# A mixture-of-experts stage on TensorE: one column group per expert, split final sums, and discarded passes

### What is the reference?

```python
# hierarchical_moe: each token goes to 2 of 32 experts (FF = 256)
combine = jnp.sum(jax.nn.one_hot(e_idx, N_EXPERTS, dtype=f32) * w_sel[..., None], axis=-2)
def expert(acc, inp):
    wg, wu, wd, c = inp
    hid = jax.nn.silu(h @ wg) * (h @ wu)
    return acc + (hid @ wd) * c[..., None].astype(h.dtype), None
# in the block
x = x + hierarchical_moe(h, ...)
return rmsnorm(x, norm_final)
```

### What does the change do?

A column group now belongs to an expert. A 2 MB transfer holds a quarter of the contraction (two of eight row tiles) for all four experts of the batch, and the four experts' sums grow side by side in one PSUM bank. The four `turn` steps are gone. The activation acts on one 128x256 tile for the batch, and two 128x128 transposes turn it. In all batches but the last the two halves of the next gather stand around that transposition. An eleventh home for left down halves takes the room of the removed tiles. In the last batch the right down half is stored as four pieces (two column quarters by two row halves, each for all four experts), is multiplied quarter by quarter, and is added to the sums in two parts of 256 columns. `stay_busy` stands at five places of the last batch, all in the down part: one ahead of the left half and one ahead of each of the four pieces of the right. The final scaling and the stores are spread over ScalarE and VectorE and two queues.

```diff
@@ -120,10 +120,11 @@
 
 
 
-BATCH_C = ["GU0.c", "GU1.c", "T0.c", "GU2.c", "T1.c", "GU3.c", "T2.c", "T3.c", "WT.c"]
+BATCH_C = ["GU.c", "HT.c", "WT.c"]
+PIECES_GU = KT // 2
 GATHER_N, DOWN_C, FINAL_C = ["G0.n", "G1.n"], ["O0.c", "O1.c"], ["NF0.c", "NF1.c"]
 SUMMED = ((0, 0), (1, 0), (0, 1), (1, 1))
-SEG = dict(first=GATHER_N, body=BATCH_C + GATHER_N + DOWN_C, last=FINAL_C + BATCH_C + DOWN_C)
+SEG = dict(first=GATHER_N, body=BATCH_C + GATHER_N + DOWN_C, last=FINAL_C + BATCH_C + DOWN_C + ["O2.c"])
 
...
+        def piece_used(r, b, i):
+
+            if i < PIECES_GU - 1:
+                return s_used, (r * NB + b) * (PIECES_GU - 1) + i + 1
+            return step_full("body", "GU.c", r, b)
 
         def rounds(eng, body):
 
...
             def reload_gu(e):
-                last = (e - NGU) // BE
...
+                            gather_part(n, t, h, o)
+
+                def gather_half(n, h):
+
+                    pe.wait_ge(s_sel, n * TT + TT)
+                    o = start(f"G{h}.n")
+                    for t in range(TT):
+                        gather_part(n, t, h, o)
 
                 def weight_transposes(n):
...
-                def gate_up(j):
-
-                    gate_up_w, _, wait, _ = weights[j]
-                    o = start(f"GU{j}.c")
-                    if seg == "last" and j in (1, 2):
-                        stay_busy(o, 2)
-                    pe.wait_ge(*wait)
-                    for kk in range(2):
-                        if j == 0:
-                            pe.wait_ge(*step_out("body", f"G{kk}.n", r, (NB - 1 if seg == "last" else b) - 1))
-                        for c in range(4):
-                            k = 4 * kk + c
-                            ins = mm(o[c * C:(c + 1) * C, :], hg[:, k, j * C:(j + 1) * C],
-                                     gate_up_w[:, k, :, :].rearrange("p w f -> p (w f)"), kk == 0, kk == 1)
-                    end(f"GU{j}.c", ins)
-
-                def turn(j):
-
-                    out(f"GU{j}.c")
-                    o = start(f"T{j}.c")
-                    for q in range(4):
-                        ins = mm(o[:, q * C:(q + 1) * C], gu_sb[:, j % 2, q * P:(q + 1) * P], fold, True, True)
-                    end(f"T{j}.c", ins)
-
-                def down(h, o=None):
-
-                    o = start(f"O{h}.c") if o is None else o
+                def gate_up():
+
+                    o = start("GU.c")
+                    for i in range(PIECES_GU):
+                        w, _, wait, _ = weights[i]
+                        pe.wait_ge(*wait)
+                        if i % 2 == 0:
+                            pe.wait_ge(*step_out("body", f"G{i // 2}.n", r, (NB - 1 if seg == "last" else b) - 1))
+                        for k in range(2):
+                            for j in range(BE):
+                                ins = mm(o[j * C:(j + 1) * C, :], hg[:, 2 * i + k, j * C:(j + 1) * C], w[:, k, j, :],
+                                         i == 0 and k == 0, i == PIECES_GU - 1 and k == 1)
+                        if i < PIECES_GU - 1:
+                            ins.then_inc(s_used, 1)
+                    end("GU.c", ins)
+
+                def turn_hidden():
+
+                    out("GU.c")
+                    o = start("HT.c")
+                    for f in range(2):
+                        ins = nc.tensor.transpose(o[:, f * P:(f + 1) * P], hid_e[:, f * P:(f + 1) * P], ident)
+                    end("HT.c", ins)
+
+                def down(h):
+
+                    o = start(f"O{h}.c")
                     for j in range(BE):
                         pe.wait_ge(*weights[j][3][h])
                     for f in range(2):
                         for j in range(BE):
-                            ins = mm(o[j * C:(j + 1) * C, :], hide[:, j, f, :],
+                            ins = mm(o[j * C:(j + 1) * C, :], hide[:, f, j * C:(j + 1) * C],
                                      weights[j][1][h][:, f, :], f == 0, f == 1)
                     end(f"O{h}.c", ins)
 
@@ -1186,22 +1200,14 @@
                     for h in range(2):
                         o = start(f"NF{h}.c")
                         end(f"NF{h}.c", mm(o[:, :], ones[0:1, :], nf[0:1, h * 512:(h + 1) * 512], True, True))
-                gate_up(0)
-                gate_up(1)
-                turn(0)
-                gate_up(2)
-                turn(1)
-                gate_up(3)
-                turn(2)
-                turn(3)
+                gate_up()
+                if seg == "body":
+                    gather_half(n + 1, 0)
+                turn_hidden()
+                if seg == "body":
+                    gather_half(n + 1, 1)
                 weight_transposes(n)
-                if seg == "body":
-                    gather(n + 1)
-                for j in range(BE):
-                    if seg == "last" and j == BE - 1:
-                        o0 = start("O0.c")
-                        stay_busy(o0, 1)
-                    out(f"T{j}.c")
+                out("HT.c")
                 if seg == "body":
                     down(0)
                     down(1)
@@ -1210,17 +1216,37 @@
                     combine(1)
                     return
 
-                def final_sum(t, h):
-                    add(2 * t + h, selWT[:, t * P:(t + 1) * P], o_sb[:, h, :], False, True).then_inc(s_sum, 1)
-                down(0, o0)
-                down(1)
+                def final_sum(t, c0, c1):
+                    return nc.tensor.matmul(bank[4 + 2 * t + c0 // 512][:, c0 % 512:c0 % 512 + c1 - c0], selWT[:, t * P:(t + 1) * P],
+                                            o_sb[:, c0 // 512, c0 % 512:c0 % 512 + c1 - c0], start=False, stop=True,
+                                            skip_group_check=True)
+
+                def down_quarter(q, spare_bank):
+
+                    o = start(f"O{1 + q}.c")
+                    for f in range(2):
+                        _, homes, _, waits = weights[2 * q + f]
+                        stay_busy(spare_bank, 1)
+                        pe.wait_ge(*waits[1])
+                        w = homes[1].rearrange("p k n -> p (k n)").rearrange("p (j n) -> p j n", j=BE)
+                        for j in range(BE):
+                            ins = mm(o[j * C:(j + 1) * C, 0:256], hide[:, f, j * C:(j + 1) * C], w[:, j, :], f == 0, f == 1)
+                    end(f"O{1 + q}.c", ins)
+
+                stay_busy(start("O1.c"), 1)
+                down(0)
                 out("WT.c")
                 out("O0.c")
-                final_sum(0, 0)
-                final_sum(1, 0)
+                final_sum(0, 0, 512).then_inc(s_sum, 1)
+                final_sum(1, 0, 512).then_inc(s_sum, 1)
+                down_quarter(0, start("O2.c"))
                 out("O1.c")
-                final_sum(0, 1)
-                final_sum(1, 1)
+                final_sum(0, 512, 768)
+                final_sum(1, 512, 768)
+                down_quarter(1, bank[place(seg, "O1.c", r, b)[0]])
+                out("O2.c")
+                final_sum(0, 768, D).then_inc(s_sum, 1)
+                final_sum(1, 768, D).then_inc(s_sum, 1)
...
-                def tanh(j):
-                    job = f"T{j}.c"
-                    act.wait_ge(*step_full(seg, job, r, b))
-                    nc.scalar.activation(th_sb[:, j, :, :].rearrange("p f s -> p (f s)"), bank[place(seg, job, r, b)[0]][:, 0:2 * C],
-                                         ACT.Tanh, scale=0.5).then_inc(s_tanh, 1)
+                def tanh():
+                    act.wait_ge(*step_full(seg, "GU.c", r, b))
+                    nc.scalar.activation(th_sb, bank[place(seg, "GU.c", r, b)[0]][:, 0:FF], ACT.Tanh, scale=0.5).then_inc(s_tanh, 1)
                 if seg == "first":
...
                         out_of(f"NF{h}.c", nf[:, h * 512:(h + 1) * 512])
-                out_of("GU1.c", gu_sb[:, 1, :])
-                tanh(0)
-                tanh(1)
-                out_of("GU3.c", gu_sb[:, 1, :])
-                tanh(2)
-                tanh(3)
-                out_of("WT.c", selWT[:, :], slice(0, S))
+                tanh()
                 if seg == "body":
                     gathered()
+                out_of("HT.c", hide.rearrange("p f s -> p (f s)"), slice(0, 2 * P))
+                out_of("WT.c", selWT[:, :], slice(0, S))
                 out_of("O0.c", o_sb[:, 0, :])
...
+                nc.scalar.activation(final[:, t, 0:512], final[:, t, 0:512], ACT.Copy, scale=st[:, 38 + t:39 + t]).then_inc(s_fq, 1)
+            for t in range(TT):
+                act.wait_ge(s_fq, t + 1)
+                act.dma_start(out[0, t * P:(t + 1) * P, 0:512], final[:, t, 0:512]).then_inc(s_out, 16)
 
...
-                def hidden(j):
-
-                    dve.wait_ge(s_tanh, n * BE + j + 1)
-                    k, _ = place(seg, f"T{j}.c", r, 0)
-                    h, t = (v[:, j, :, :].rearrange("p f s -> p (f s)") for v in (hide, th_sb))
```

(106 more changed lines are left out.)

### What did one profiled run look like?

The page is one execution under the profiler, slowest core; times in us unless marked ns, Lnnn a source line. Parts: engine busy times, 40 slices in busy tenths (PEclk is TensorE's granted clock), DMA queues, the critical chain, the costliest instruction groups (busy, mean ns, idle before and its releaser), DMA issues.

```text
span 486.6 us, 6412 instructions
## 1 busy us (share of the span) xinstructions
PE 469.0 (96%) x2522; PEld 262.2 (54%) x2522; DVE 210.2 (43%) x499; ACT 90.6 (19%) x245; POOL 23.8 (5%) x44
## 2 busy tenths in 40 slices
PE   9999999999999999999999989999999999969993
PEld 5599745564555555454444855463636364525451
DVE  1663128828865668688621462121322222122013
ACT  1000123314333011100002431021112021102112
POOL 2020000400000010000011200000000000000001
PEclk9999999999999999999999997999999999999997
DMA  8999639319107009959994599999999999999952
GB/s 261 431 419 374 217 102 365 154 23 428 70 22 325 0 0 367 405 214 417 384 397 189 197 379 428 385 432 430 415 434 421 431 430 415 436 418 436 420 236 90
DMA packets 24813, 150.80 MB, mean 310 GB/s; under 512 B 5420, under 2 KB 7885, under 8 KB 18254
## 3 DMA queue, kind: packets, MB, share of 16 engines
q1 hardware_dynamic: 19440, 147.36, 74.1%
q10 hardware_dynamic: 5342, 3.00, 2.0%
HBM read 147.73 MB, written 2.62 MB: 309 GB/s over the span
## 4 chain that ended last, share of the span: by engine, by line
PE 86%; DMA 6%; DVE 4%; issue 1%; ACT 0%; POOLq 0%; POOL 0%; SPq 0%; DVEq 0%; ACTq 0%
PE bank L666 43%; PE bank L691 31%; DMA spare<-in_moe_gate_up 6%; PE bank L1093 5%; PE bank L1126 5%; PE bank L697 2%; DVE ring L1649 0%; DVE nsa L1558 0%; PE bank L1136 0%; DVE nsa L2036 0%; DVE rt L1558 0%; POOLq L149 0%; DVE ring L1655 0%; ACT hT_and_y L1535 0%; DVE qkT L1677 0%
## 5 line engine op out<-in xcount | busy, mean ns | idle before, releaser
L2036 DVE COPY nsa<-bank 128x512 f32<-128x512 f32 x32 | 22.1, 691 | 92.3 <-PE bank L666 71.3
L691 PE MATMUL bank<-ring,x 128*128 128x512 f32 x128 | 57.3, 594 | 0.0
L666 PEld LDWEIGHTS bank<-cst,nsa 128*128 128x128 f32 x256 | 31.2, 195 | 23.4 <-issue 17.1
L691 PE MATMUL bank<-ring,hT_and_y 128*128 128x512 f32 x96 | 43.4, 597 | 0.0
L1486 ACT ACTIVATE nsa<-bank 128x512 f32<-128x512 f32 x32 | 19.1, 597 | 113.9 <-PE bank L666 95.7
L666 PE MATMUL bank<-ring,nsa 128*32 128x512 f32 x304 | 38.5, 632 | 0.4 <-DMA ring<-in_moe_gate_up 0.4
L691 PEld LDWEIGHTS bank<-ring,x 128*128 128x128 f32 x128 | 23.8, 190 | 27.6 <-issue 27.5
L666 PE MATMUL bank<-cst,nsa 128*128 128x32 f32 x256 | 33.9, 282 | 1.2 <-DVE nsa L2036 1.2
L1126 PE MATMUL bank<-selection,Tb 128*128 128x128 f32 x256 | 30.2, 276 | 0.3 <-DVE selection L1965 0.3
L2046 DVE SCALAR_TENSOR_TENSOR cst<-cst,bank 128x64 f32<-128x64 f32 x32 | 7.1, 221 | 52.6 <-ACT cst L1494 52.6
L1093 PE MATMUL bank<-nsa,selection 128*128 128x512 f32 x64 | 29.6, 605 | 0.0
(11 more groups left out here) (258 smaller groups left out, 671.5 us busy)
## 6 DMA issues: line engine op xcount, KB each, us to landing
ring<-in_moe_gate_up SPq DMA_DIRECT2D x19, 2048.0 KB, 20.6
ring<-in_dense SPq DMA_DIRECT2D x17, 2048.0 KB, 9.8
hT_and_y<-in_moe_gate_up SPq DMA_DIRECT2D x5, 2048.0 KB, 19.9
spare<-in_moe_gate_up SPq DMA_DIRECT2D x4, 2048.0 KB, 19.0
vr_and_gr<-in_moe_gate_up SPq DMA_DIRECT2D x4, 2048.0 KB, 16.5
nsa<-in_moe_down SPq DMA_DIRECT2D x9, 512.0 KB, 16.0
windows<-in_moe_down SPq DMA_DIRECT2D x8, 512.0 KB, 17.1
qkT<-in_moe_down SPq DMA_DIRECT2D x8, 512.0 KB, 15.2
```

Of the source, the lines that this page charges most:

```text
L666: return nc.tensor.matmul(o, l, r, start=s, stop=e)
L691: ins = nc.tensor.matmul(o, l[:, k, :], r[:, k, :], start=first and k == 0, stop=last and k == n - 1, skip_group_check=True)
L2036: V.tensor_copy(dst, bank[k][:, src]).then_inc(emptied[k], 1)
```

### How fast was the old version?

| | |
|---|---|
| median of three runs | 488.38 us (486.93 to 488.73) |
| the profiled execution, its own time | 488.22 us |
| its span in the profile | 486.6 us |
| TensorE busy | 469.0 us (96%) |
| VectorE busy | 210.2 us (43%) |
| ScalarE busy | 90.6 us (19%) |
| bytes moved by DMA | 150.80 MB, mean 310 GB/s |
| expert stage, from the first gate and up product | 291.6 us to the end |

### Did it help?

Run time went up by 1.0%.

The changed kernel takes 492.64 us (median of four runs, 490.79 to 495.6) against 488.14 us for the kernel before. The ratio is 1.0103, 95% interval 1.0074 to 1.0132: 1.0%, or 5.0 us, slower. The profiled execution has a span of 489.9 us, 3.3 us more than before. That execution, at 491.79 us, was the second quickest of the four of the changed kernel, so its trace shows less of the loss than the medians do.

A forecast was written before the change was run, and what follows sets the result against it. Loads bound the kernel: last byte near 467.5 us, TensorE's 19 us chain ending 9 us behind it near 476.5, then an 8.7 us end, with 1 to 2 us possible for the clock; 486.8 us predicted, range 482.5 to 490.5.

The forecast's parts named there:

- the loads set the pace: Steady batches: TensorE needs some 18 us instead of 22, the loads about 29 us, so the 4 us saved vanish in waits.
- behind the last gate and up transfer stand 4 MB of down weights, 10 us: Last batch: 10 us of down weights follow the last gate and up transfer; the last byte lands at about 467.5.
- The size of the chain: Last batch on TensorE, behind the last gate and up transfer: 19 us including five discarded groups, ending near 476.5.
- The end: Kernel's end, behind the last batch's sums: stays at 8.7 us.
- The first gain: Weight loads: the eleventh home and earlier reloads may bring the last byte forward by 1 to 2 us, to about 467.5.
- the forecast's way to the slow side: Last batch's down part: clock stays low, adding 4 us, kernel 490.5 us; chance of slower overall 0.18.

### Why was the prediction wrong?

The kernel was forecast at 486.8 us, in a range of 482.5 to 490.5, with 18% for slower. It took 492.64 us, 1.0% more than before.

**The main cause** of the loss is the discarded TensorE groups of the last batch (a group is four matmuls whose results are overwritten), in the place that they got. In the profiled execution TensorE could start on the last quarter of the gate and up weights at 461.0 us. Behind it the changed kernel has one serial chain of 19.7 us, with nothing else for TensorE to do, and all five groups stand in it, about 1.0 us each. With them taken out alone the kernel took 490.09 us, ratio 1.0032 instead of 1.0103: 3.5 us less (95% bounds about 1.3 and 5.6), where 5.0 us had been lost. The kernel before has five groups of the same size in its last batch. Taking those out saved only 1.2 us (ratio 0.9975), since TensorE then waited 2.8 us for loads and ran one product at half clock. The number of groups did not change, their cover did.

What the move of the groups alone made is the difference, 2.2 us, with 95% bounds of about 0 and 4.5. The other 2.8 us are less sure. The division of the right down half is the likely second part. Undone as well, with both halves multiplied back to back, the time came to 487.86 us, ratio 1.0006, and undone alone, with the groups kept, to 490.94 us, ratio 1.0079; the differences are 1.3 and 1.2 us, each within overlapping intervals. What is left then, mainly the column groups with the whole chain behind one transfer, stands 1.5 us above the kernel before without its groups (1.0006 against 0.9975), again at the edge of the noise.

**Where the saving went.** The prediction said that the loads set the pace and that about 4 us of TensorE's time saved per batch would turn into waits. That held. TensorE was busy for 24.8 us less, but it started on the last gate and up transfer of the seventh batch at 436.25 us, against 436.69 before. With 4.1 us of discarded work put back into each of seven batches, 29 us in all, the kernel took 495.42 us, only 3 us more than the changed kernel (1.0165 against 1.0103, intervals overlapping).

**The step that failed** is the term "behind the last gate and up transfer stand 4 MB of down weights, 10 us". It put the last landing 10 us ahead of the last byte, near 457.5. Measured, TensorE got its last piece at 461.0, while the loads fell off at about 468, as forecast. That is 3.5 us, and as the chain hangs on this landing, all of it went to the end. The size of the chain was near: 19 us forecast, 19.7 measured. The sums ended at 480.71 instead of 476.5. With 0.5 us more in the end behind them and 0.3 us more between the span and the time of the execution, the profiled execution came to 491.79 us, 5.0 us above the forecast; the median lies another 0.9 us higher. The discarded groups, the main cause of the loss against the kernel before, were in the forecast's chain with 5 us and are not what it missed.

Why the landing was so late can be read from the trace after (stretches; the last number is GB/s):

```profile
461.00:463.00 2.00, 1.92 (x16) 0.42 (x16) 0.00 (x0) 0.01 (x1) 0.00 (x0) 1.00 1.00 410
463.00:468.00 5.00, 3.40 (x28) 1.80 (x28) 0.84 (x2) 1.03 (x3) 0.00 (x0) 1.00 0.97 396
468.00:475.00 7.00, 5.55 (x41) 3.22 (x38) 0.42 (x1) 1.97 (x5) 0.00 (x0) 1.00 0.06 26
```

From 461.0 on 0.82 + 1.98 + 0.18 = 3.0 MB were moved, but 4.2 MB of down weights stand behind that transfer in the queue. So 1.2 MB of later transfers had moved before this one was complete. The Trainium skill, page "DMA: Bandwidth & Descriptors", section "Why a DMA increments its semaphore by 16 and not by 1", says that a transfer runs on up to 16 engines which finish independently. The trace agrees: it keeps the sixteen increments of the transfer's semaphore one by one. The first came at 457.23 us, the fifteenth at 459.38, and the sixteenth, which TensorE waits for, at 460.96. So the forecast's 457.5 is where the first share of the transfer ended, not the last. A spread of about 2.1 us from the first to the last increment stands in this trace for every 2 MB transfer that was complete between 434 and 455 us; the other 1.6 us are one increment that falls behind the rest at this transfer. In the eight kept traces, both kernels and all variants, the spread of the last gate and up transfer is 2.0 to 4.1 us, and it was complete at 460.96 to 463.63 us. What holds the last increment back is not shown.

The kernel before had the same late landing, 461.97 us, and did not feel it: TensorE came to those weights at 466.45. The change took work off TensorE until the landing was what it waited for, and then all that stood behind the landing counted.

**The end** was taken over as 8.7 us from a point 0.8 us before the last sum was complete. Counted from the end of the last sum it was 7.9 us before and 9.2 us after. With the old scaling and stores put back, the kernel took 494.23 us and its end was 9.1 us long, so the order of the stores is not the cause. The traces point to the division of the right half. GpSimd's power, which the last scalings wait for, starts 1.0 us after the last sum in the kernel before and 2.0 us after it in the changed kernel. In both runs that multiply the right half whole and keep the new order of the end, it is 1.0 us again. With sums of 256 columns the last sum is complete sooner after its copy, but VectorE takes about as long as before over its own multiplications (1.29 and 0.68 us) before it can give GpSimd the mean squares. The other 0.3 us are within what ends of the same order differ by (8.6 to 9.3 us in three traces).

**The first gain did not come.** The eleventh home and earlier reloads were to bring the last byte forward by 1 to 2 us. The seventh batch's last transfer was used 0.4 us earlier, but in the other runs with the change at 436.85 to 439.50 us, and at 439.30 in the kernel before without its groups. The last down weights were complete at 471.0 us, against 471.9 before, and at 471.2 to 472.8 in the other runs with the change. One execution differs from another by as much as the forecast gain, and no gain shows.

**The clock** was the forecast's way to the slow side (the clock low through the down part, 490.5 us). In the profiled execution the time ended there for another reason: the down part ran at a granted clock of 1.00, the 2.4 GHz level. The low level, 1.2 GHz, showed in pieces (the work on one gate and up transfer) behind waits of 2.9 us in the batches before (2.67 to 3.49 us instead of 1.92), where TensorE had slack. It does scatter onto the path: in the run with the old end the last piece took 3.51 us, with neither groups nor division 3.59, and in three runs that had their discarded groups (the one with the old end, the one with the right half whole, the one with discarded work in seven batches) the left down half began at half clock, 1.06 us a product. The four executions of the changed kernel point the same way: 490.79 and 491.79 us at a mean granted clock of 0.977, 493.49 at 0.973, 495.60 at 0.966. So a part of the median's loss may be clock that the profiled execution does not show; how much, no run separates. The Trainium skill, page "TensorE: Matmul & The Clock Gate", section "HAM oscillation — how this bites in real kernels", describes a kernel whose work per piece is shorter than the wait for the next and so begins every piece at the low clock. The trace agrees in part: some pieces behind waits took 3.4 us, others in the same batches 1.92.

### What carries over to other kernels?

Discarded matmuls that are meant to hold the clock are free only in front of a wait that is longer than they are. When a change makes TensorE leaner, look again at each one: here the same five cost 1.2 us in the old order and 3.5 us in the new, and where the left down half stood right behind one, it still ran at half clock in three traces. Where loads set the pace, less work on an engine is worth only what it shortens behind the last landing. So a layout in which the last transfer feeds all experts at once puts the whole activation and down chain there: without any groups it still took 15.3 us from the last landing, where the kernel before, groups included, had 12.3 us left when it came to its last expert. To place a landing, take the last of a transfer's increments and not the bytes behind it over the bandwidth: here that was 3.5 us too early.

### What did the runs show of the hardware that was not expected?

A saturated queue of 2 MB and 512 KB transfers is not finished transfer by transfer. About 1.2 MB of later ones had moved when the last 2 MB one was complete, some 3 us at 410 GB/s. Its sixteen semaphore increments were spread over 3.7 us (457.23 to 460.96), and over 2.0 to 4.1 us in the eight traces; in five of them one increment alone came 0.9 to 2.1 us behind the other fifteen.

A wait need not be long for the clock to fall, and need not make it fall. Waits of 1.63 us left the next products at 0.59 us in the kernel before without its groups, while 0.95 us was followed by products of 1.06 us. In the changed kernel waits of 2.9 us were followed by 3.4 us or by 1.92 us. What decides in each case is not shown by these runs.
